# A split-precision down projection with rows stationary and its units dealt among the up projection's

## The chip, the cores and the metric

One Trainium2 chip; the kernel runs on 8 of its cores, which share nothing while they run. The time is that of the slowest core, in microseconds (us).

## What is computed

One hybrid layer: a gated short convolution and a gated DeltaNet in parallel, their merge through W_o, then a squared-ReLU MLP and the last RMSNorm. The change is in the last two lines of this:

```
mixed = sigmoid(gate_a) * y_a + sigmoid(gate_b) * y_b
h = x + mixed @ w_o                                             # 1024 -> 1024
f = square(relu(rmsnorm(h, norm2_g) @ w_up)) @ w_down           # 1024 -> 4096 -> 1024
y = rmsnorm(h + f, final_g)
```

Each core finishes 144 rows: 128 of the prompt (SEQ 1024 over 8 cores) and 16 of one running stream. D_MODEL is 1024, D_FF 4096, everything float32.

## The kernel before

Until the merge each core works on the prompt up to its own rows (projections, the chunked delta rule). That part is the same in both kernels.

**Units.** All weight matrices from the gates on are cut into units of 128 x 1024 floats (512 KB), listed in UNITS in the order in which TensorE takes them: 8 `wo`, then 32 `up`, then 32 `dn` (8 tiles of 128 outputs, each in 4 parts of 1024 inputs). A job is the accumulation of one output tile in one PSUM bank; `bank_of` gives the bank, `released` says which semaphore frees it.

**Split precision.** From `wo` on each matrix product is three fp32r products. A unit arrives in one of four ring slots (L575, on SyncE's queue, which waits on L574 until the unit four before it has been split). ScalarE rounds it to w_hi (L1285), VectorE or GpSimd subtracts to get w_lo (L1685, L1913; `lo_at` says which). There are NSPLIT = 6 buffers of either. `plan()` lists for each unit n first w_hi(n+5) and w_lo(n+5), then unit(n), and each engine follows that order.

**Products** (split_products). Weights are stationary, the activations move. `x[:, k]` holds 144 columns of high parts and 144 of low parts: L1004 multiplies w_hi by both (288 columns), L1005 w_lo by the high ones (144 columns). A unit is 8 such pairs. So outputs lie with features on the partitions and the rows of the batch along the free axis.

**Hidden rows.** After two up units ScalarE copies the second half of both results (L1344), VectorE adds (L1764) and squares the positive part (L1768), and one pair later ScalarE rounds it (L1353, the high part of `hidden`) and GpSimd subtracts (L1961, the low part).

**The norms.** The MLP's norm is applied behind the down projection: relu squared scales with the square of 1/rms, so f is the product times 1/(mean + eps), and h is multiplied by (mean + eps) once (L1777) so that both can be added before one scaling (L1783 to L1787). The mean comes from folded squares (L1957) and a product with ones (L1031). For the last norm ScalarE squares each finished tile (L1289), GpSimd adds them up (L1951), TensorE sums over the partitions (L1042, L1043), GpSimd takes the power -0.5 (L1965), VectorE puts it on a diagonal (L1795), TensorE spreads it over the partitions (L1050) and VectorE multiplies (L1800). Products whose result nobody reads stand between (L1055).

Of the kernel before, what the change touches and what calls it, by code (L numbers as in the profile page):

```python
# [30 lines left out]
P = 128  # L31
# [42 lines left out]
N_WARM = 3  # L74

def _unit_list():
# [3 lines left out]
    def add(kind, i):  # L82
        parts = 4 if kind == "dn" else 1
        for part in range(parts):
            units.append((kind, i, part, len(jobs)))
# [25 lines left out]
    for i in range(KD):  # L111
        add("dn", i)
# [44 lines left out]
OUT_PARTS = ((0, 5), (5, KD))  # L157
N_SPARE = (12, 8)
# [6 lines left out]
UP_BANKS = (0, 1, 4, 5, 6, 7, 2, 3)  # L165
UP_PAIRS = TF // 2
N_MIX = next(n for n, u in enumerate(UNITS) if u[0] == "wo")


def constants():  # L170
# [7 lines left out]
    return c  # L178

# [88 lines left out]
def build():  # L268
# [9 lines left out]
    y_t = dram("y_t", (P, KD, OWN), "ExternalOutput")  # L278
# [156 lines left out]
    def late(name, *shape, dt=F32):  # L435
# [14 lines left out]
    hf, hfsq, yy = late("hf", KD, OWN), late("hf_squares", KD, OWN), late("y_sb", KD, OWN)  # L450
    hfg = late("hf_gained", KD, OWN)
    hfsum = wo_t[:, 0, :]
    rr2, den2, h_den = late("mlp_scale", OWN), lo_t[:, 0, :], late("h_by_mean", KD, OWN)
    f_s, f_t = late("f_sum", OWN), late("f_scaled", OWN)
    diag_f = late("diag_f", OWN)
# [29 lines left out]
    mix_hi, mix_lo, part_act, hs_hi, hs_lo, sq_hid, hid_hi, hid_lo, f_sum, hfg_done = (  # L485
        sem(n) for n in ("mix_hi", "mix_lo", "part_act", "hs_hi", "hs_lo", 
                         "sq_hid", "hid_hi", "hid_lo", "f_sum", "hfg_done"))
# [17 lines left out]
    mlp_ssq, mlp_root, hf_done, hfsq_done, fin_ssq, fin_mean, fin_root, fin_diag, fin_bc, y_done_f, outs = (  # L505
        sem(n) for n in ("mlp_ssq", "mlp_root", "hf_done", "hfsq_done", "fin_ssq", "fin_mean", "fin_root",
                         "fin_diag", "fin_bc", "y_out", "outs"))
    h_folded, hf_folded, up_read = sem("h_folded"), sem("hf_folded"), sem("up_read")
# [13 lines left out]
                           UP_BANKS[(job - UP_JOB) % 8] if UP_JOB <= job < UP_JOB + TF else job % 4)  # L522
# [45 lines left out]
    with ps_es, nc.Block() as block:  # L568
        @block.sync
        def _(sp):  # L570
            def load_unit(n):
                m = slot_before(n)
                if m >= 4 and not in_a(n):
                    sp.wait_ge(*(lo_at[m] if m >= N_MIX else (unit_done, m + 1)))  # L574
                sp.dma_start(slot_of(n), w_units[n]).then_inc(loaded_at(n)[0], 16)  # L575
# [72 lines left out]
            a, b = OUT_PARTS[0]  # L648
            sp.wait_ge(y_done_f, 1)
            sp.dma_start(y_t[:, a:b, :], yy[:, a:b, :]).then_inc(outs, 16)  # L650
            sp.wait_ge(outs, 6 * 16)

        @block.tensor
        def _(pe):
# [304 lines left out]
            def unit(n):  # L959
                kind, i, part, job = UNITS[n]  # L960
                bank, first = bank_of(job), before(job)
# [6 lines left out]
                if n >= N_MIX:  # L968
                    split_unit(n, kind, i, part, bank)
                    return  # L970
# [16 lines left out]
            def split_products(n, kind, i, part, bank, k0, k1):  # L987
                hi, lo = sw_hi[(n - N_MIX) % NSPLIT], sw_lo[(n - N_MIX) % NSPLIT]
                for k in range(k0, k1):
# [4 lines left out]
                    elif kind == "up":  # L994
# [3 lines left out]
                    else:  # L998
                        x = hidc[:, 8 * part + k, :, :]
                        if i == 0:  # L1000
                            pe.wait_ge(hid_lo, (8 * part + k) // 2 + 1)
                    w = slice(k * P, (k + 1) * P)
                    first, last = k == 0 and part == 0, k == KD - 1 and (kind != "dn" or part == 3)
# [7 lines left out]
            def split_unit(n, kind, i, part, bank):  # L1011
# [15 lines left out]
                if kind == "dn" and i == 0 and part == 0:  # L1027

                    pe.wait_ge(h_folded, 3)
                    pe.wait_ge(*released[max(m for m in range(job_of["dn", 0]) if bank_of(m) == 4)])  # L1030
                    mm(ps[:, 4, 0:OWN], ones, hsq[:, 0, :], start=True, stop=True).then_inc(mlp_ssq, 1)  # L1031
                if kind == "dn" and part == 3 and i == KD - 1:

                    pe.wait_ge(hf_folded, KD - 2)
                    mm(ps[:, 5, 0:1], hfsum[:, 0:P], ones[:, 0:1], start=True, stop=False)
                    mm(ps[0:SLEN, 7, 0:1], hfsum[:, P:OWN], ones[:, 0:1], start=True, stop=False)

            def last_sums():

                d = KD - 1  # L1040
                pe.wait_ge(hfsq_done, KD)
                mm(ps[:, 5, 0:1], hfsq[:, d, 0:P], ones[:, 0:1], start=False, stop=True)  # L1042
                mm(ps[0:SLEN, 7, 0:1], hfsq[:, d, P:OWN], ones[:, 0:1], start=False, stop=True).then_inc(fin_ssq, 1)  # L1043

            def end():
                spare(N_SPARE[0])
                last_sums()
                spare(N_SPARE[1])
                pe.wait_ge(fin_diag, 2)
                mm(ps[:, 6, 0:OWN], ones, diag_f[:, :], start=True, stop=True).then_inc(fin_bc, 1)  # L1050

            def spare(count):

                for n in range(count):
                    mm(ps[:, 4, 0:2 * OWN], sw_hi[(NU - 1 - N_MIX) % NSPLIT][:, 0:P], hidc[:, n, :, :], start=True, stop=True)  # L1055
# [3 lines left out]
                    "gates": lambda n: gates3() if n == 4 else None, "end": lambda n: end(),  # L1059
# [7 lines left out]
        def _(act):  # L1067
# [219 lines left out]
            def finish(d):  # L1287
                act.wait_ge(hf_done, d + 1)
                fn(hfsq[:, d, :], hf[:, d, :], ACT.Square).then_inc(hfsq_done, 1)  # L1289
                nc.scalar.mul(hfg[:, d, :], hf[:, d, :], vec[:, V_FG + d:V_FG + d + 1]).then_inc(hfg_done, 1)  # L1290

            def end():
                a, b = OUT_PARTS[1]
                act.wait_ge(y_done_f, 2)
                nc.scalar.dma_start(y_t[:, a:b, :], yy[:, a:b, :]).then_inc(outs, 16)

            def unit(n):
# [36 lines left out]
                elif kind in ("wo", "up") or part == 3:  # L1334
# [11 lines left out]
                    def after(k):  # L1346
# [7 lines left out]
                        else:  # L1354
                            finish(k)
# [8 lines left out]
                elif kind == "dn" and part == 0 and i:  # L1364
                    finish(i - 1)
# [12 lines left out]
        def _(dve):  # L1378
# [318 lines left out]
            def unit(n):  # L1697
# [59 lines left out]
                elif kind == "up":  # L1757
# [8 lines left out]
                    if pair > 1:  # L1766
                        dve.wait_ge(hid_lo, pair - 1)
                    both(hid[:, pair % 2, :, :], up_s[:, :, :], 0.0, up_s[:, :, :], ALU.max, ALU.mult).then_inc(sq_hid, 1)  # L1768
                elif kind == "dn" and part == 0 and i == 0:

                    dve.wait_ge(mlp_ssq, 1)
                    scalar(den2[:, :], ps[:, 4, 0:OWN], 1.0 / D, EPS, ALU.mult, ALU.add).then_inc(mlp_root, 1)
                    dve.wait_ge(mlp_root, 1)
                    nc.vector.reciprocal(rr2[:, :], den2[:, :]).then_inc(mlp_root, 1)
                elif kind == "dn" and part == 2 and i == 0:
                    dve.wait_ge(mlp_root, 1)
                    tensor(h_den[:, :, :], hh[:, :, :], den2[:, None, :].to_broadcast([P, KD, OWN]), ALU.mult).then_inc(h_den_done, 1)  # L1777
                elif kind == "dn" and part == 3:
                    dve.wait_ge(unit_done, n + 1)
                    dve.wait_ge(h_den_done, 1)  # L1780
                    if i:
                        dve.wait_ge(hf_done, i)
                    tensor(f_s[:, :], ps[:, bank, OWN:2 * OWN], h_den[:, i, :], ALU.add).then_inc(f_sum, 1)  # L1783
                    dve.wait_ge(f_sum, i + 1)
                    tensor(f_t[:, :], ps[:, bank, 0:OWN], f_s[:, :], ALU.add).then_inc(dve_read, 1)
                    dve.wait_ge(*released[job])
                    tensor(hf[:, i, :], f_t[:, :], rr2[:, :], ALU.mult).then_inc(hf_done, 1)  # L1787

            def end():
                dve.wait_ge(fin_ssq, 1)  # L1790
                scalar(fm[:, 0:1], ps[:, 5, 0:1], 1.0 / D, EPS, ALU.mult, ALU.add).then_inc(fin_mean, 1)
                scalar(fm[0:SLEN, 1:2], ps[0:SLEN, 7, 0:1], 1.0 / D, EPS, ALU.mult, ALU.add).then_inc(fin_mean, 1)
                dve.wait_ge(fin_root, 1)
                dve.wait_ge(set_up, N_SET + 2)
                scalar(diag_f[:, 0:P], ident, fr[:, 0:1], None, ALU.mult).then_inc(fin_diag, 1)  # L1795
                scalar(diag_f[0:SLEN, P:OWN], ident[0:SLEN, 0:SLEN], fr[0:SLEN, 1:2], None, ALU.mult).then_inc(fin_diag, 1)
                dve.wait_ge(fin_bc, 1)
                dve.wait_ge(hfg_done, KD)
                for a, b in OUT_PARTS:
# [229 lines left out]
```

## Time and profile before

| | us |
|---|---|
| median of 2 runs | 456.94 (456.64 to 457.25) |
| the profiled execution | 458.07 |
| its slowest core, first to last instruction | 456.1 |
| the other seven cores | 450.1 to 455.4 |
| TensorE busy | 431.5 (95%) |
| VectorE, ScalarE, GpSimd busy | 313.0, 220.6, 109.3 |
| DMA | 72.35 MB, mean 159 GB/s |

The profile is of one execution on the slowest core. Matmuls are pipelined, so the time of one runs into the next; the distance between the starts of two is what one costs. In the names of tiles `ps` is PSUM, `w_ring` the ring of raw units, `hidden` the split hidden rows. A line such as L1004 is a line of the kernel before.

### The profile page before, as it was taken

To read this page: it belongs to the slowest core of one execution; us is meant where nothing else is said; L and a number is where in the kernel's file an instruction comes from. 1 tells how busy PE (TensorE), PEld (TensorE's weight loads), DVE (VectorE), ACT (ScalarE), POOL (GpSimd) and SP (SyncE) were. 2 spreads that over 40 slices of the span, in tenths; PEclk is the share of its full clock that TensorE was granted. 3 is DMA by queue.
4 is the path that set the end of the run, shared out by engine and by line. 5 is a ranking of instruction groups with operands and counts; after the bars stand their busy time and mean duration, and the time that the engine had idled before them with its cause. 6 is when DMAs were issued, how large, how long until landed. Compare 5 with 4: busy or idle time off the path is not lost.

```text
span 456.1 us, 10385 instructions; the slowest of 8 cores (450.1 to 456.1 us)
## 1 busy us (share of the span) xinstructions
PE 431.5 (95%) x3513; PEld 412.1 (90%) x3513; DVE 313.0 (69%) x577; ACT 220.6 (48%) x486; POOL 109.3 (24%) x161
## 2 busy tenths in 40 slices
PE   5899999999999999899999989899999999899995
PEld 2899999899999989898988888899999989899995
DVE  0894787789885887534444447778888888777662
ACT  2961333377774432423346234256576566565550
POOL 1001010032210457682000001022365553110110
PEclk9799999999999999999999999999999999899999
DMA  6921011101305587544222165668678777778741
GB/s 184 322 86 49 0 47 46 48 0 49 139 1 186 163 269 249 177 140 142 93 69 73 48 234 189 188 195 281 216 239 269 242 236 242 250 267 259 254 149 53
DMA packets 22063, 72.35 MB, mean 159 GB/s; under 512 B 2936, under 2 KB 4476, under 8 KB 22012
## 3 DMA queue, kind: packets, MB, share of 16 engines
q1 hardware_dynamic: 21436, 70.97, 47.3%
q10 hardware_dynamic: 576, 0.72, 0.4%
q8 instruction: 29, 0.48, 0.4%
q14 instruction: 22, 0.18, 0.1%
HBM read 70.51 MB, written 1.17 MB: 157 GB/s over the span
## 4 chain that ended last, share of the span: by engine, by line
PE 68%; DVE 11%; issue 7%; DMA 7%; ACT 4%; POOL 1%; DVEq 1%; SPq 0%; POOLq 0%; ACTq 0%
PE ps L1004 16%; PE ps L984 15%; PE ps L661 10%; PE ps L1005 6%; DMA w_ring<-w_units 5%; DVE acc L1528 3%; PE ps L978 3%; PE ps L882 2%; PE ps L867 2%; DVE w_lo L1685 2%; DMA x_raw<-x_t 2%; PE ps L894 2%; PE ps L668 2%; PE ps L784 2%; PE ps L780 2%
## 5 line engine op out<-in xcount | busy, mean ns | idle before, releaser
L1685 DVE TENSOR_TENSOR w_lo<-w_ring,w_hi 128x1024 fp32r<-128x1024 f32 x61 | 79.7, 1321 | 17.7 <-ACT w_hi L1285 17.3
L1285 ACT CAST w_hi<-w_ring 128x1024 fp32r<-128x1024 f32 x67 | 69.9, 1047 | 39.8 <-DMA w_ring<-w_units 30.6
L984 PE MATMUL ps<-xn,w_ring 128*128 128x144 f32 (+1 forms) x512 | 69.4, 294 | 1.3 <-DMA w_ring<-w_units 1.1
L984 PEld LDWEIGHTS ps<-xn,w_ring 128*128 128x128 f32 x512 | 66.1, 194 | 2.4 <-issue 1.8
L661 PE MATMUL ps<-x_hi,kv_hi 128*128 128x348 f32 (+1 forms) x192 | 63.8, 332 | 4.4 <-DVE x_lo L1405 4.3
L1004 PE MATMUL ps<-hidden,w_hi 128*128 128x288 f32 x256 | 64.4, 345 | 1.7 <-POOL hidden L1961 1.3
L1004 PE MATMUL ps<-h_scaled,w_hi 128*128 128x288 f32 x256 | 63.5, 337 | 1.9 <-POOL w_lo L1913 1.5
L661 PE MATMUL ps<-x_hi,kv_lo 128*128 128x348 f32 (+1 forms) x192 | 62.4, 325 | 0.0
L661 PE MATMUL ps<-x_lo,kv_hi 128*128 128x348 f32 (+1 forms) x192 | 62.4, 325 | 0.0
L1005 PE MATMUL ps<-hidden,w_lo 128*128 128x144 f32 x256 | 58.5, 234 | 0.0
L1005 PE MATMUL ps<-h_scaled,w_lo 128*128 128x144 f32 x256 | 55.4, 235 | 0.0
L1004 PEld LDWEIGHTS ps<-hidden,w_hi 128*128 128x128 f32 x256 | 48.7, 193 | 2.3 <-issue 2.3
L1005 PEld LDWEIGHTS ps<-hidden,w_lo 128*128 128x128 f32 x256 | 49.4, 195 | 0.0
L1004 PEld LDWEIGHTS ps<-h_scaled,w_hi 128*128 128x128 f32 x256 | 46.6, 189 | 2.8 <-issue 2.6
L1005 PEld LDWEIGHTS ps<-h_scaled,w_lo 128*128 128x128 f32 x256 | 47.2, 191 | 0.0
L661 PEld LDWEIGHTS ps<-x_hi,kv_hi 128*128 128x128 f32 x192 | 36.7, 191 | 7.0 <-issue 6.9
L661 PEld LDWEIGHTS ps<-x_lo,kv_hi 128*128 128x128 f32 x192 | 36.8, 192 | 0.0
L661 PEld LDWEIGHTS ps<-x_hi,kv_lo 128*128 128x128 f32 x192 | 36.8, 192 | 0.0
L1528 DVE SCALAR_TENSOR_TENSOR acc<-pre,vec,acc 128x1043 f32<-128x1043 f32 x24 | 33.3, 1388 | 3.5 <-ACT acc L1155 1.6
L1961 POOL TENSOR_TENSOR hidden<-hidden_sq,hidden 128x288 fp32r<-128x288 f32 x16 | 21.0, 1312 | 24.1 <-ACT hidden L1353 24.1
L1913 POOL TENSOR_TENSOR w_lo<-w_ring,w_hi 128x1024 fp32r<-128x1024 f32 x6 | 15.6, 2593 | 40.5 <-ACT w_hi L1285 35.8
L1640 DVE SCALAR_TENSOR_TENSOR s_chain<-s_chain,egl,ps 128x128 f32<-128x128 f32 x28 | 7.9, 342 | 17.9 <-PE ps L894 17.9
(283 smaller groups left out, 768.1 us busy)
## 6 DMA issues: line engine op xcount, KB each, us to landing
w_ring<-w_units SPq DMA_DIRECT2D x107, 512.0 KB, 4.8
x_raw<-x_t SPq DMA_DIRECT2D x7, 520.0 KB, 11.5
kv_raw<-w_kv SPq DMA_DIRECT2D x7, 512.0 KB, 3.5
w_over_a<-w_units SPq DMA_DIRECT2D x4, 512.0 KB, 5.8
kv_raw<-w_units SPq DMA_DIRECT2D x2, 512.0 KB, 4.0
x_res<-x_t SPq DMA_DIRECT2D x1, 576.0 KB, 4.4
w_over_hi<-w_units SPq DMA_DIRECT2D x1, 512.0 KB, 5.1
w_over_lo<-w_units SPq DMA_DIRECT2D x1, 512.0 KB, 6.5
```

The lines of the kernel that those rows point to most:

```text
L661: done = mm(ps[:, bank, 0:b - a], y[:, s, w], x[:, k, a:b], start=(k == 0 and n == 0), stop=(k == KD - 1 and n == 2))
L668: done = mm(ps[:, BA_BANK[g], 0:b - a], w8c[:, k, :], x[:, k, a:b], start=(k == 0 and n == 0), stop=(k == KD - 1 and n == 1))
L780: mm(ps[0:n, 7, h * P:h * P + n], gi[0:n, c % 2, h, 0:n], low[0:n, 0:n], start=True, stop=True)
L978: done = mm(ps[:, bank, m * OWN:(m + 1) * OWN], w(4 * m + k), ins[:, k, :], start=(k == 0), stop=(k == 3))
L984: done = mm(ps[:, bank, 0:wide], w(k), xn[:, k, NOWN - wide:NOWN], start=(k == 0), stop=(k == KD - 1))
L1004: whole = lambda: mm(ps[:, bank, 0:2 * OWN], hi[:, w], x, start=first, stop=last)
L1005: rest = lambda: mm(ps[:, bank, 0:OWN], lo[:, w], x[:, 0, :], start=False, stop=False, skip_group_check=True)
L1285: nc.scalar.copy(sw_hi[m % NSPLIT][:, :], slot_of(n)).then_inc(hi_act, 1)
L1528: both(acc[:, :], pre[:, f % 2, w:w + wide], cw(H + f, w), acc[:, :], ALU.mult, ALU.add).then_inc(conv_done, 1)
L1685: tensor(sw_lo[m][:, :], slot_of(n), sw_hi[m][:, :].bitcast(F32), ALU.subtract).then_inc(lo_dve, 1)
L1913: tensor(sw_lo[m][:, :], slot_of(n), sw_hi[m][:, :].bitcast(F32), ALU.subtract).then_inc(lo_pool, 1)
L1961: tensor(hidc[:, f, 1, :], hid[:, pair % 2, :, :], hidc[:, f, 0, :].bitcast(F32), ALU.subtract).then_inc(hid_lo, 1)
```

## The change

The down projection is turned round. A `dn` unit is now 128 rows of w_down by all 1024 outputs. The hidden rows of the 128 prompt rows are stationary (high and low part), the weights move, 512 columns a product, into two banks (ROW_BANK 4 and 5) that accumulate over all 32 units. The result has the batch rows on the partitions. The 16 stream rows are done in plain f32 from the raw unit in the ring (small_rows): GpSimd copies their hidden columns to `hid_s`, and four products with 16 stationary columns each fill one group of 32 array columns, each with 256 of the outputs, into bank 2. They run two units ahead of their unit (SMALL_LEAD), and SyncE waits for them before it refills the slot.

The order: after up unit i, for odd i above DOWN_LAG = 4, come the down units i-5 and i-4; so six up units, then two down and two up in turn, and the last four down units. Up jobs use four banks in place of eight. Every late w_lo is VectorE's; before, every sixth in the up projection was GpSimd's.

The norms: the mean is taken along with one more column each for the rows and the short rows (SSQ_AT); h x mean is added into the banks by products with the identity (H_AT). At the end ScalarE squares straight from PSUM with a sum along the free axis, GpSimd takes the power of a column and multiplies it with the MLP's scale, and VectorE and ScalarE scale the two halves and the short rows. Gains come with a new input `finals` (128 x 1408 floats), loaded after the tails.

```diff
-    for i in range(KD):
-        add("dn", i)
+        if i % 2 and i > DOWN_LAG:
+            for k in (i - DOWN_LAG - 1, i - DOWN_LAG):
+                units.append(("dn", 0, k, len(jobs) - i - 1 + TF))
+    for k in range(TF - DOWN_LAG, TF):
+        units.append(("dn", 0, k, len(jobs)))
+    jobs.append(("dn", 0))
...
+ROW_BANK, SMALL_BANK, COL_BANK, SMALL_LEAD = (4, 5), 2, 3, 2
+SSQ_AT, DEN_AT, H_AT, ADD_AT = 18, 21, 24, TF - 2
-UP_BANKS = (0, 1, 4, 5, 6, 7, 2, 3)
+UP_BANKS = (0, 1, 6, 7)
...
-        at_row, at_up = N_MIX + NSPLIT <= n < N_MIX + KD + AHEAD, N_MIX + KD + AHEAD <= n < N_MIX + KD + TF
-        e = lo_pool if at_row and n % 3 == 0 or at_up and n % 6 == 0 else lo_dve
+        at_row = N_MIX + NSPLIT <= n < N_MIX + KD + AHEAD
+        e = lo_pool if at_row and n % 3 == 0 else lo_dve
...
+                if m in DOWN_OF:
+                    sp.wait_ge(small_done, DOWN_OF.index(m) + 1)
                 sp.dma_start(slot_of(n), w_units[n]).then_inc(loaded_at(n)[0], 16)
...
+            def small_rows(n):
+
+                k = DOWN_OF.index(n)
+                pe.wait_ge(*loaded_at(n))
+                if k == 0:
+                    pe.wait_ge(h_done, KD)
+                pe.wait_ge(hid_lo, 2 * (k // 2 + 1))
+                rows_in = 32 if k == 0 else SLEN
+                x = hid_s[:, :, :].rearrange("p k t -> p (k t)")[:, k * SLEN:k * SLEN + rows_in]
+                for g in range(4):
+                    done = mm(ps[32 * g:32 * g + rows_in, SMALL_BANK, 0:QD], x, slot_of(n)[:, g * QD:(g + 1) * QD],
+                              start=(k == 0), stop=(k == TF - 1), skip_group_check=True, tile_position=(0, 32 * g))
+                done.then_inc(small_done, 1)
...
+                def rows_half(half, products):
+                    for m, (x, w) in enumerate(((0, hi), (1, hi), (0, lo))):
+                        if m in products:
+                            done = mm(ps[:, ROW_BANK[half], :], hidc[:, k, x, 0:P], w[:, half * HALF:(half + 1) * HALF],
+                                      start=first and m == 0, stop=last and m == 2, skip_group_check=True)
+                    return done
...
+                rows_half(0, (0, 1, 2))
+                rows_half(1, (0, 1, 2)).then_inc(unit_done, 1)
...
+                if k == H_AT:
+
+                    pe.wait_ge(h_den_done, 1)
+                    for d in range(KD):
+                        a = d % 4 * P
+                        mm(ps[:, ROW_BANK[d // 4], a:a + P], h_den[:, d, 0:P], ident, start=False, stop=False, skip_group_check=True)
+                    for d in (0, 2, 4, 6, 1, 3, 5, 7):
+                        g, a = d // 2, d % 2 * P
+                        mm(ps[32 * g:32 * g + SLEN, SMALL_BANK, a:a + P], h_den[:, d, P:OWN], ident, start=False, stop=False,
+                           skip_group_check=True, tile_position=(0, 32 * g))
...
+                act.wait_ge(sums_done, 2)
+                fn(f_sq[:, :], ps[:, ROW_BANK[0], :], ACT.Square, scale=rcol[:, 0:1], accum_out=f_ssq[:, 0:1]).then_inc(squared, 1)
+                act.wait_ge(sums_done, 3)
+                act.wait_ge(squared, 2)
+                fn(f_sq[:, :], ps[:, ROW_BANK[1], :], ACT.Square, scale=rcol[:, 0:1], accum_out=f_ssq[:, 1:2]).then_inc(squared, 1)
+                act.wait_ge(fin_root, 1)
+                act.wait_ge(gained, 2)
+                nc.scalar.mul(y_r[:, 0:HALF], y_r[:, 0:HALF], fr[:, 0:1]).then_inc(y_act, 1)
...
+                dve.wait_ge(squared, 2)
+                both(y_r[:, 0:HALF], ps[:, ROW_BANK[0], :], rcol[:, 0:1], fin[:, F_G:F_G + HALF], ALU.mult, ALU.mult).then_inc(gained, 1)
+                scalar(f_half[:, 0:1], f_ssq[:, 0:1], 1.0 / D, EPS, ALU.mult, ALU.add).then_inc(half_mean, 1)
+                dve.wait_ge(half_mean, 1)
+                dve.wait_ge(squared, 3)
+                both(fm[:, 0:1], f_ssq[:, 1:2], 1.0 / D, f_half[:, 0:1], ALU.mult, ALU.add).then_inc(fin_mean, 1)
+                dve.wait_ge(fin_root, 2)
+                both(y_r[:, HALF:D], ps[:, ROW_BANK[1], :], f_half[:, 1:2], fin[:, F_G + HALF:F_END], ALU.mult, ALU.mult).then_inc(y_done_f, 1)
...
+                        copy(hid_s[:, f, :], hid[:, pair % 2, :, P:OWN]).then_inc(hid_lo, 1)
...
                 pool.wait_ge(fin_mean, 2)
                 tensor(fr[:, :], fm[:, :], halfs[:, 0:2], ALU.pow).then_inc(fin_root, 1)
+                pool.wait_ge(fin_root, 1)
+                tensor(f_half[:, 1:2], fr[:, 0:1], rcol[:, 0:1], ALU.mult).then_inc(fin_root, 1)
```

## Rows read from the trace of the kernel before

**Rows 1.** The page: the span, and TensorE's granted clock in 40 slices
```profile
span 456.1 us, 10385 instructions; the slowest of 8 cores (450.1 to 456.1 us)
...
PEclk9799999999999999999999999999999999899999
```

**Rows 2.** The chain that ended last: start us, us, what
```profile
315.81 0.37 PE ps L1004
...
447.22 1.79 PE ps L1055 x12
```

**Rows 3.** Stages: us, then busy PE, PEld, DVE, ACT, POOL; clock; DMA share, GB/s
```profile
331.00:339.00 8.00, 8.00 (x67) 8.00 (x67) 6.56 (x8) 6.14 (x9) 4.89 (x3) 1.00 0.71 238
...
414.00:430.00 16.00, 16.00 (x134) 16.00 (x133) 10.25 (x13) 9.18 (x11) 1.73 (x2) 1.00 0.78 259
...
387.80:390.06 2.26, 0.92 (x7) 0.64 (x6) 0.52 (x3) 1.52 (x3) 1.26 (x3) 1.00 0.96 364
390.06:393.50 3.44, 3.44 (x16) 3.44 (x17) 2.98 (x4) 1.86 (x2) 0.01 (x1) 0.54 0.42 150
```

**Rows 4.** Timeline, TensorE in a unit: start us, us, engine, line, operation
```profile
384.92 0.34 PE L1004 MATMUL ps<-hidden,w_hi 128*128 128x288 f32 x1
...
387.61 0.34 PE L1004 MATMUL ps<-hidden,w_hi 128*128 128x288 f32 x1
```

**Rows 5.** TensorE's waits, 316 to 447 us: total, times, longest us
```profile
PE ps L1004 <- POOL w_lo L1913: 1.5, 2, 1.1
PE ps L1004 <- POOL hidden L1961: 1.3, 2, 1.1
```

**Rows 6.** Timeline, last product and the end
```profile
446.63 0.34 PE L1004 MATMUL ps<-hidden,w_hi 128*128 128x288 f32 x1
...
447.21 0.31 DVE L1783 TENSOR_TENSOR f_sum<-ps,h_by_mean 128x144 f32<-128x144 f32 x1 [3.71 <-PE ps L1004]
...
449.86 0.71 POOL L1965 TENSOR_TENSOR final_rsqrt<-final_mean,minus_half 128x2 f32<-128x2 f32 x1 [5.24 <-DVE final_mean L1792]
...
453.47 0.35 ACTq L1295 DMA_DIRECT2D y_t<-y_sb  x1
```

**Rows 7.** Timeline, key and value projection, first and last of nine products
```profile
99.80 0.32 PE L661 MATMUL ps<-x_hi,kv_hi 128*128 128x344 f32 x1
...
101.06 0.32 PE L661 MATMUL ps<-x_hi,kv_lo 128*128 128x344 f32 x1
```

**Rows 8.** The chain, plain f32 products of 128 columns
```profile
223.37 0.89 PE ps L894 x8
```

**Rows 9.** Timeline, TensorE on blocks of the array, recurrence
```profile
219.03 0.44 PE L800 MATMUL ps<-inv_t,minus_a 32*32 32x32 f32 x16
219.40 0.38 PE L882 MATMUL ps<-rhs,t_t 128*128 128x128 f32 x1
...
205.84 0.34 PE L811 MATMUL ps<-inner,inv 32*32 32x32 f32 x10
206.00 0.21 PE L814 MATMUL ps<-inv,inner 32*32 32x32 f32 x1
206.01 0.22 PE L811 MATMUL ps<-inner,inv 32*32 32x32 f32 x3
...
206.11 0.32 PE L814 MATMUL ps<-inv,inner 32*32 32x32 f32 x5
```

**Rows 10.** ScalarE's timeline, L1961 and w_ring by tile (ns, us), one load in the chain
```profile
347.02 1.05 ACT L1285 CAST w_hi<-w_ring 128x1024 fp32r<-128x1024 f32 x1 [0.34 <-DMA w_ring<-w_units]
347.98 0.42 ACT L1353 CAST hidden<-hidden_sq 128x288 fp32r<-128x288 f32 x1
...
L1961 POOL TENSOR_TENSOR hidden<-hidden_sq,hidden x16: 791/1320/1881, 328.8 to 389.1; 128x288 fp32r<-128x288 f32 x16
...
368.01 3.82 DMA w_ring<-w_units
...
DMA to landing us min/median/max: 3.1/4.8/8.9
```

More of the change, by code:

```diff
@@ L82, in add @@
     def add(kind, i):
-        parts = 4 if kind == "dn" else 1
-        for part in range(parts):
-            units.append((kind, i, part, len(jobs)))
+        units.append((kind, i, 0, len(jobs)))
         jobs.append((kind, i))
@@ L178, in constants, with finals @@
     return c
+def finals(gain):
+    i, j = np.arange(P)[:, None], np.arange(P)[None, :]
+    f = np.zeros((P, F_END), np.float32)
+    f[:, F_ADD:F_ADD + P] = (i % 32 < SLEN) & (i % SLEN == j % SLEN)
+    f[:, F_GS:F_GS + QD] = np.repeat(gain.reshape(4, QD), 32, axis=0)
+    f[:, F_G:F_END] = gain[None, :]
+    return f
 def plan():
@@ L960, in unit @@
                 kind, i, part, job = UNITS[n]
+                if kind == "dn":
+                    down_unit(n, part)
+                    if n + SMALL_LEAD in DOWN_OF:
+                        small_rows(n + SMALL_LEAD)
+                    return
                 bank, first = bank_of(job), before(job)
@@ L969, in unit @@
                     split_unit(n, kind, i, part, bank)
+                    if n + SMALL_LEAD in DOWN_OF:
+                        small_rows(n + SMALL_LEAD)
                     return
@@ L997, in split_products @@
                             pe.wait_ge(hs_lo, k + 1)
[L998 to L1001, printed above, removed]
                     w = slice(k * P, (k + 1) * P)
-                    first, last = k == 0 and part == 0, k == KD - 1 and (kind != "dn" or part == 3)
+                    first, last = k == 0, k == KD - 1
                     whole = lambda: mm(ps[:, bank, 0:2 * OWN], hi[:, w], x, start=first, stop=last)
@@ L1038, in last_sums @@
[L1038 to L1050, printed above, removed]
@@ new lines, in down_unit @@
+            def down_unit(n, k):
+                pe.wait_ge(*lo_at[n])
+                hi, lo = sw_hi[(n - N_MIX) % NSPLIT], sw_lo[(n - N_MIX) % NSPLIT]
+                pe.wait_ge(hid_lo, 2 * (k // 2 + 1))
+                first, last = k == 0, k == TF - 1
+                def rows_half(half, products):
[4 more added lines that the diff above has]
+                    return done
+                if last:
+                    rows_half(0, (0, 1, 2)).then_inc(sums_done, 1)
+                    rows_half(1, (0, 1, 2)).then_inc(sums_done, 1)
+                    return
+                rows_half(0, (0, 1, 2))
+                rows_half(1, (0, 1, 2)).then_inc(unit_done, 1)
+                if k == SSQ_AT:
+                    pe.wait_ge(h_folded, 3)
+                    mm(ps[:, COL_BANK, 0:OWN], ones, hsq[:, 0, :], start=True, stop=True)
+                    mm(ps[:, COL_BANK, OWN:OWN + 1], hsq[:, 0, 0:P], ones[:, 0:1], start=True, stop=True)
+                    for g in range(4):
+                        done = mm(ps[32 * g:32 * g + 32, COL_BANK, OWN + 1:OWN + 2], hsq[:, :, :].rearrange("p k t -> p (k t)")[:, P:P + 32],
+                                  ones[:, 0:1], start=True, stop=True, tile_position=(0, 32 * g))
+                    done.then_inc(mlp_ssq, 1)
+                if k == ADD_AT:
+                    pe.wait_ge(squared, 1)
+                    pe.wait_ge(res_in, 32)
+                    mm(ps[:, COL_BANK, OWN + 2:OWN + 3], fin[:, F_ADD:F_ADD + P], f_ssq[:, 2:3], start=True, stop=True).then_inc(sums_done, 1)
+                if k == H_AT:
[7 more added lines that the diff above has]
+                           skip_group_check=True, tile_position=(0, 32 * g))
@@ L1363, in unit, with small_squares @@
                         after(i)
-                elif kind == "dn" and part == 0 and i:
-                    finish(i - 1)
+                elif kind == "dn" and part == TF - 3:
+                    small_squares()
+            def small_squares():
+                act.wait_ge(mlp_root, 3)
+                act.wait_ge(small_done, TF)
+                fn(f_sq[:, 0:QD], ps[:, SMALL_BANK, 0:QD], ACT.Square, scale=rcol[:, 1:2], accum_out=f_ssq[:, 2:3]).then_inc(squared, 1)
             todo = {"rows": lambda n: rows_scale(), "turn": lambda n: turn_gates(), "conv": conv, "convo": conv_out,
@@ L1766, in unit @@
                     if pair > 1:
-                        dve.wait_ge(hid_lo, pair - 1)
+                        dve.wait_ge(hid_lo, 2 * (pair - 1))
                     both(hid[:, pair % 2, :, :], up_s[:, :, :], 0.0, up_s[:, :, :], ALU.max, ALU.mult).then_inc(sq_hid, 1)
-                elif kind == "dn" and part == 0 and i == 0:
+                elif kind == "dn" and part == SSQ_AT + 1:
                     dve.wait_ge(mlp_ssq, 1)
[L1772 to L1776, printed above, removed]
-                    tensor(h_den[:, :, :], hh[:, :, :], den2[:, None, :].to_broadcast([P, KD, OWN]), ALU.mult).then_inc(h_den_done, 1)
[L1778 to L1787, printed above, removed]
@@ L1789, in end @@
[L1789 to L1801 removed]
+                    scalar(den2[:, :], ps[:, COL_BANK, 0:OWN], 1.0 / D, EPS, ALU.mult, ALU.add).then_inc(mlp_root, 1)
@@ L1996, in unit_block @@
             return block(whole[kind], 2 * i * P, 2 * P, 0, WA)
-        return block(whole[kind], i * P, P, part * D if kind == "dn" else 0)
+        return whole["dn"][part * P:(part + 1) * P] if kind == "dn" else block(whole[kind], i * P, P)
     shared = {
@@ L2003 @@
         "table": constants(),
+        "finals": finals(np.asarray(final_g)),
     }
```

100 lines of the change are left out of this document (47 added, 53 removed).

## The prediction

> **What bounds the kernel now.** I read the page first. The span is 456.1 us and TensorE's clock is at full speed nearly everywhere [rows 1]; TensorE is busy in 95% of the span. The chain of waits comes next: the up and down projections run from 315.8 us to the last product at about 446.8 us, 131.0 us in all [rows 2]. The stages show TensorE busy for 16.00 of 16 us in the middle of the down projection while VectorE has 10.25 and ScalarE 9.18 [rows 3]. So there TensorE is the limit, at full clock, and nothing else is near it.
>
> One weight unit holds 8 pairs of products, 288 columns with the high part of the weights and 144 with the low part. In the timeline eleven pairs take 2.69 us (384.92 to 387.61), so 0.2445 each [rows 4], so a unit takes 1.96 us and 64 units take 125.2 us. The 5.8 us that are left are waits and clock. TensorE waits 1.5 us for a low part that GpSimd makes and 1.3 us for the hidden rows that GpSimd finishes [rows 5]. Behind the last of these waits, at the seam of up and down, the granted clock was 0.54 for 3.44 us, so 1.2 GHz for nearly all of it, in place of 2.4 [rows 3], and cost 3.44 x 0.46 = 1.6 us. The rest, some 1.4 us, is small. After the last product come 9.35 us of final norm, output and its landing (446.75 to 456.1) [rows 1, 6].
>
> **The down unit with rows stationary.** A new down unit is 128 rows of the hidden layer: 3 products for each half of the outputs, 6 products of 512 columns, 3072 in all, where the old unit had 16 products and 3456 columns. No row of before has 512 columns; the nearest is the key/value projection, nine products of 344 columns that start 0.158 us apart (99.80 to 101.06) [rows 7]. 344 columns at 2.4 GHz are 0.143 us, so a product costs 0.014 us beside its columns; in the pairs of 288 and 144 it was 0.245 - 0.180 = 0.065 for two. The bounds are 0.213 (columns alone) and 0.245 us (with half of 0.065). I take 0.213 + 0.014 = 0.227, by the row that is nearest in size, so a unit is 1.36 us (1.28 to 1.47), and 32 are 43.6 us in place of 62.6.
>
> **The 16 short rows.** They were 16 of 144 moving columns and cost 3 x 16 columns in 8 products, 0.16 us a unit. Now each unit has 4 products in plain f32, one for each group of 32 columns of the array, 256 columns long. Each f32 product is two instructions: 128 columns, x8, take 0.89 us [rows 8], so 0.11 us for each instruction, or two cycles a column. 256 columns are 0.213 us an instruction, 0.43 us a product. Four in parallel cost 0.43 us, one after another 1.71 us. What speaks for parallel: the 32x32 products of the recurrence. Of L811, which alternates between two blocks of the array, 16 instructions fill about 0.25 us; L814, at one block, has starts 0.03 us apart. L814 stands behind all of L811 in the program, yet it starts at 206.00, with three instructions of L811 behind it (206.01 x3) [rows 9]. And it shares its array rows with one block of L811, as the four column groups here do. So products on different blocks neither wait for each other nor keep the order of the program. I take 0.43 us.
>
> The array also changes its partition twice for each unit. Where 16 small instructions of L800 end, the last starts at 219.03 + 0.44 - 0.19 = 219.28 and the first full-size one at 219.40; 0.03 of the 0.12 us are its columns, so the change costs some 0.09 us, and I take as much for the way in [rows 9]. I take 0.19 for both, so 0.62 us a unit and 19.8 us for 32; the bounds are 0.43 and 1.9 us. "TensorEngine Tiling (Array Packing)" of the Trainium skill, section Key Properties, says that a change of tiling mode drains TensorE. The row agrees, with its 0.09 us; without a drain the 32 units would save 6 us.
>
> **Sum for TensorE.** 32 up units 62.6; down 43.6; short rows 19.8; H_AT adds h x mean, 8 f32 products of 128 columns (0.22 each, 1.8) and 8 on column groups (two rounds of 0.21, and 0.19), 2.4 together; the sums of squares 0.5. That is 128.9 us against 125.2 and 0.3 for the old mean: the new form costs TensorE 3.4 us more, as the short rows take more than the wider products give.
>
> **What the new order waits for.** The weights of a down unit stay in their ring slot until small_rows has used them, so SyncE loads unit n+4 only when the short rows of n are done, two units ahead of n. Call a period two up and two down units. ScalarE has w_hi(n+5) ahead of its work for unit n, in order. In each period, at the second up unit, that is the down unit whose load has just been issued, and the cast of the hidden rows for the next down pair is queued behind it, then GpSimd, then the short rows. This is a ring, one turn a period:
> short rows 0.43; from the end of a product to its reader 0.46 (446.63 plus 0.12 of columns, VectorE at 447.21) [rows 6]; load 3.8 (the load at 368.01, issued when little else was in flight, took 3.82; the median is 4.8, up to 8.9) [rows 10]; w_hi 0.96 until the cast starts (347.02 to 347.98), cast 0.43; GpSimd's subtraction 1.32 (0.79 to 1.88, beside VectorE's low parts) [rows 10] and its new copy of 32 columns, 0.35 by estimate (a quarter of the subtraction); four handovers between engines of 0.15, an estimate (TensorE's, which is the longest, took 0.24, 446.63 + 0.34 to 447.21). Sum 8.35, taken as 8.3 us. The load has few others beside it, as the three before it were issued together some 5.5 us earlier, so I take 3.8.
> TensorE's own work in a period is 2 x 1.96 + 2 x (1.36 + 0.62) = 7.88. It waits 0.42 us in each of 12 periods, 5.0 us; the 13th, with the h products, hides it. VectorE had 6.56 and ScalarE 6.14 of 8 us in the up projection with two pairs of hidden rows (331 to 339); a period has one pair and four low parts, so less; 2.1 MB in 8.3 us are 250 GB/s where 259 were moved [rows 3]: none is the bound. The finals (720 KB) go ahead of the unit loads at the first up unit; at 260 GB/s 2.8 us of transfers, of which I let 1.0 reach TensorE (0 to 2.8).
> What the change takes away: the four GpSimd low parts with their 1.5 us and the seam with 1.3 and 1.6 us; these are in the 131.0 and not in the new sum. Stretch after: 128.9 + 5.0 + 1.0 = 134.9, so 3.9 us longer.
>
> **The end.** From the last column: half 0 was ready 0.68 earlier, so its square (w_hi's 1024 elements a partition took 1.05, so 512 about 0.6) is under half 1. Square of half 1 0.46 to 1.15; mean and its addition to 1.6; GpSimd's power 0.71 to 2.45; the product with the scale 0.7 more, 3.2; VectorE's half 1 0.68 (144 elements took 0.31, so some 0.15 and one ns an element), 4.05; short rows 0.3; issues at 4.1 and 4.45; and 2.6 from the last issue to the end, as before (453.47 to 456.1) [rows 6]: 7.05 us. Before 9.35, so 2.3 us less (bounds 1.5 and 3.2). The product that spread the scale, the spare products, diag_f and the two parts of y_sb go.
> In all + 3.9 - 2.3 = + 1.6 us. The profiled execution took 458.1 us and the median is 456.9, 0.25% apart; the sum is made against the former (459.7 after) and I put the difference on the median: 458.5.
>
> **Rivals.**
> 1. The load lands at the median, 4.8. The ring is 9.3, TensorE waits 1.42 in 12 periods: 12 us more, 470.5. For it: most loads of before. Against it: those were mostly issued one behind the other, with two in flight; this one follows a pause.
> 2. The ring closes sooner than TensorE's work (GpSimd 0.8, load 3.5): 128.9 + 1.0 - 131.0 - 2.3 gives 453.5. With no cost for the change of partition 447.5, with products of 0.213 us 445: faster by over 2% only if these hold too. For it: loads of 3.5 and GpSimd at 0.79 do occur, but not mostly.
> 3. The slower side: the two f32 instructions of a product keep the order of the program, so that a group's second waits for its first and the next group starts only beside it. Five turns of 0.213 are 1.07, with the change of partition 1.26: TensorE needs 9.1 in a period and the stretch is 128.9 + 32 x 0.64 + 1 = 150.4, so 474. It decides the sign of a clear loss at 1.05 us for the short rows: the ring grows by one, TensorE by two of the excess, some 19 x 0.43 = 8 us (13 periods and the 6 last units). Against it are the starts of L814 [rows 9]. "TensorE: Matmul & The Clock Gate" of the Trainium skill, Part 3, states strict order of starts and ends for matmuls on tiles; that would be this case. The rows of L814 do not agree with it.
> 4. No parallel at all: 1.71 + 0.19, 1.28 more in 32 units, 41 us; stretch 170.9, less the end: 494.5.
> 5. The end does not shorten (the chain through two GpSimd operations and the third output costs what it saves): 461.
>
> Waits as long as 0.42 us in 8 do not lower the clock by what is seen: the clock fell only behind the 2.3 us stretch with 0.92 busy [rows 3]. If it fell in each period, rival 1 would be worse by 1.6 us a time.
>
> **Chances.** The forecast with rival 5 0.57 (452 to 463); rival 1 0.13; rival 2 0.13, a good half of it within 2%; rival 3 0.13; rival 4 0.04. Within 2% (about what a measurement of this kernel tells from no change, 9 us) are the forecast, most of rival 2 and a part of 1: 0.65; faster 0.07; slower 0.28. The range leaves out the fastest of rival 2 and the upper part of 3 and 4: 450 to 474.
>
> **What would show it.** Rows of 512 columns 0.227 apart (over 0.245 would cost 3 us); the four short products of a unit in 0.43 to 0.5 us with overlapping starts; TensorE idle ahead of small_rows of every other down unit, released by GpSimd's copy, 0.4 us each; loads of down units issued behind small_rows and landing in 3.8 us; no idle at lower clock at the seam; end 7 us after the last product. Wrong if the short rows take over 1 us, or if TensorE has no idle time between 322 us and the last down units.

## The result, and the profile after

The changed kernel takes 483.7 us (median of 11 runs), the kernel before beside it 458.0; the ratio is 1.055, 95% interval 1.052 to 1.058. It is slower by 25 us, where I had forecast 1.6 us and a range up to 474.

The page of the changed kernel, on its slowest core; the clock line answers [rows 1]:

```profile
span 482.2 us, 10301 instructions; the slowest of 8 cores (472.0 to 482.2 us)
...
PE 444.2 (92%) x3463; PEld 397.0 (82%) x3463; DVE 301.1 (62%) x559; ACT 218.6 (45%) x477; POOL 101.4 (21%) x167
...
PEclk9798999999999999999999999986999999799988
```

TensorE is no longer full from the merge on: 92% of a longer span, where before it was 95%. The same stages as in [rows 3], in the changed kernel (us, busy PE, PEld, DVE, ACT, POOL, granted clock, DMA share, GB/s):

```profile
316.00:323.00 7.00, 4.21 (x34) 4.07 (x32) 3.89 (x8) 1.84 (x5) 0.00 (x0) 0.88 0.74 279
323.00:331.00 8.00, 6.27 (x29) 5.97 (x27) 6.15 (x7) 6.58 (x10) 1.84 (x2) 0.50 0.38 131
331.00:339.00 8.00, 8.00 (x48) 5.97 (x47) 2.53 (x5) 1.36 (x3) 0.44 (x1) 0.75 0.30 80
...
363.00:371.00 8.00, 6.62 (x49) 5.57 (x48) 3.60 (x5) 3.78 (x5) 1.92 (x2) 1.00 0.69 246
371.00:379.00 8.00, 6.63 (x49) 4.93 (x49) 4.61 (x7) 3.77 (x5) 2.68 (x3) 1.00 0.77 257
...
411.00:419.00 8.00, 6.11 (x40) 5.25 (x39) 4.82 (x6) 4.75 (x6) 1.92 (x2) 0.87 0.61 209
419.00:427.00 8.00, 8.00 (x47) 6.16 (x46) 2.79 (x4) 2.58 (x4) 1.92 (x2) 0.71 0.67 233
...
459.00:467.00 8.00, 5.20 (x28) 2.86 (x21) 3.48 (x5) 3.05 (x5) 2.88 (x4) 0.85 0.27 93
467.00:475.00 8.00, 8.00 (x49) 4.72 (x49) 0.64 (x2) 0.56 (x2) 0.00 (x0) 0.93 0.00 0
```

Two things are to be seen. In the middle every engine has idle time, TensorE 1.4 us of 8, and no engine and not the transfers are full: this is a chain of latencies. And at the start, again from 417 us and once more from 464 us, the clock is at 0.5 (1.2 GHz) for a time behind a gap, as in this stretch of 2 us:

```profile
417.00:419.00 2.00, 2.00 (x9) 2.00 (x10) 1.88 (x3) 1.05 (x1) 0.00 (x0) 0.50 0.20 16
```

TensorE's waits, which answer [rows 5]:

```profile
PE ps L1064 <- POOL hidden_small L2011: 12.0, 10, 2.8
PE ps L1030 <- DVE h_scaled L1757: 2.8, 1, 2.8
PE ps L1030 <- DVE up_sum L1827: 1.7, 1, 1.7
```

The first row is the wait that I had described: the short rows (L1064) for GpSimd's copy of their hidden columns (L2011). The chain shows one turn of the ring (start us, us, what):

```profile
350.53 0.66 PE ps L1064 x8
...
351.26 4.05 DMA w_ring<-w_units
...
355.44 0.04 ACT w_hi L1341
...
355.62 0.78 issue
356.39 0.44 ACT hidden L1412
...
356.96 1.52 POOL hidden L2010
358.48 0.41 POOL hidden_small L2011
...
359.03 0.38 PE ps L1064
```

Short rows, the load of a slot they freed, w_hi (0.95, from 355.44 until the cast behind it starts), that cast, GpSimd twice, and the next short rows: 8.50 us. The links other than the load are 4.45 us, where I had 4.55. The next turns:

```profile
360.09 4.87 DMA w_ring<-w_units
...
368.69 0.66 PE ps L1064 x8
369.42 5.18 DMA w_ring<-w_units
...
378.33 0.66 PE ps L1064 x8
...
406.17 0.66 PE ps L1064 x8
406.91 5.70 DMA w_ring<-w_units
...
416.33 0.62 PE ps L1064 x8
```

From 350.53 to 416.33 there are seven turns, 9.40 us each. The loads of the ring take 4.05 to 5.70, 4.90 in the mean of the seven.

### The profile page after: what moved, and what is told of

Read it like the earlier page. It is cut to its first block, busy times and chain, and to the rows that moved or that the text cites. A ratio compares the mean times of both kernels' runs of the same rounds, so it can differ in the third digit from the quotient of the medians.

```text
span 482.2 us, 10301 instructions; the slowest of 8 cores (472.0 to 482.2 us)
## 1 busy us (share of the span) xinstructions
PE 444.2 (92%) x3463; PEld 397.0 (82%) x3463; DVE 301.1 (62%) x559; ACT 218.6 (45%) x477; POOL 101.4 (21%) x167
## 4 chain that ended last, share of the span: by engine, by line
PE 64%; DMA 16%; issue 6%; POOL 4%; DVE 4%; ACT 4%; SPq 1%; DVEq 0%; ACTq 0%; POOLq 0%
PE ps L684 20%; DMA w_ring<-w_units 14%; PE ps L1014 11%; PE ps L1078 4%; PE ps L1030 4%; PE ps L1064 3%; PE ps L1008 3%; POOL hidden L2010 2%; PE ps L905 2%; PE ps L890 2%; DMA x_raw<-x_t 2%; PE ps L917 2%; PE ps L1031 2%; PE ps L691 2%; PE ps L807 1%
## 5 line engine op out<-in xcount | busy, mean ns | idle before, releaser
L1030 PE MATMUL ps<-h_scaled,w_hi 128*128 128x288 f32 x256 | 74.5, 363 | 4.8 <-DVE h_scaled L1757 2.8
L1030 PEld LDWEIGHTS ps<-h_scaled,w_hi 128*128 128x128 f32 x256 | 52.1, 204 | 12.3 <-issue 11.7
L1031 PE MATMUL ps<-h_scaled,w_lo 128*128 128x144 f32 x256 | 57.9, 245 | 0.0
L1031 PEld LDWEIGHTS ps<-h_scaled,w_lo 128*128 128x128 f32 x256 | 51.1, 206 | 0.6
L2010 POOL TENSOR_TENSOR hidden<-hidden_sq,hidden 128x288 fp32r<-128x288 f32 x16 | 23.1, 1446 | 119.0 <-ACT hidden L1412 119.0
L1078 PE MATMUL ps<-w_hi,hidden 128*128 128x512 f32 x128 | 43.7, 423 | 0.0
L1078 PEld LDWEIGHTS ps<-w_hi,hidden 128*128 128x128 f32 x128 | 23.2, 195 | 12.7 <-issue 8.7
L1064 PE MATMUL ps<-w_ring,hidden_small 128*16 128x256 f32 (+1 forms) x256 | 21.3, 406 | 12.0 <-POOL hidden_small L2011 12.0
L1078 PE MATMUL ps<-w_lo,hidden 128*128 128x512 f32 x64 | 26.0, 406 | 0.0
L1064 PEld LDWEIGHTS ps<-w_ring,hidden_small 128*16 128x16 f32 (+1 forms) x256 | 4.6, 96 | 18.4 <-issue 16.0
```

The lines of the kernel that those rows point to most:

```text
L1030: whole = lambda: mm(ps[:, bank, 0:2 * OWN], hi[:, w], x, start=first, stop=last)
L1031: rest = lambda: mm(ps[:, bank, 0:OWN], lo[:, w], x[:, 0, :], start=False, stop=False, skip_group_check=True)
L1064: done = mm(ps[32 * g:32 * g + rows_in, SMALL_BANK, 0:QD], x, slot_of(n)[:, g * QD:(g + 1) * QD], start=(k == 0), stop=(k == TF - 1), skip ...
L1078: done = mm(ps[:, ROW_BANK[half], :], hidc[:, k, x, 0:P], w[:, half * HALF:(half + 1) * HALF], start=first and m == 0, stop=last and m == ...
L2010: tensor(hidc[:, f, 1, :], hid[:, pair % 2, :, :], hidc[:, f, 0, :].bitcast(F32), ALU.subtract).then_inc(hid_lo, 1)
```

## The experiments

All ratios are to the kernel before, run on the same chip.

**Finals late.** The 704 KB of `finals` are issued behind the last unit loads.

```diff
-                    sp.dma_start(fin[:, :], final_in).then_inc(res_in, 16)
+                if (kind, n) == ("unit", NU - 4):
+                    sp.dma_start(fin[:, :], final_in).then_inc(res_in, 16)
```

> The changed kernel with one line moved: the 720 KB of finals are issued behind the last unit loads instead of ahead of them at the first up unit. Theory start: the finals push one unit load to 8.9 us, TensorE idles 2.8 us near 320 us and then runs at half its clock for some 13 us; without them the start is as before, so 8 us less than the changed kernel, about 476 us (1.038 of the kernel before), and no slice at clock 0.5 between 316 and 336 us. Rival: the start would idle anyway, as the ring of waits catches up within two periods; then under 2 us less. The period of two up and two down units stays at 9.4 us in either case.

Measured: 1.044 (1.035 to 1.054), so 0.011 or 5 us less than the changed kernel's 1.055, with intervals that overlap by 0.002. The wait of 2.8 us for h_scaled fell to 0.3; the wait for up_sum stayed (2.4), and the clock still fell behind it (0.91 from 323, 0.73 from 331 to 347). That second cause of the low clock is the likely reason that the gain is smaller than expected.

**The order turned.** At each odd up unit the unit's own work goes ahead of the splitting of later weights.

```diff
-            steps += [w_hi(n + AHEAD - N_MIX), w_lo(n + AHEAD - N_MIX)]
-        steps.append(("unit", n))
+        first = UNITS[n][0] == "up" and UNITS[n][1] % 2 and UNITS[n][1] > DOWN_LAG
+        steps += [("unit", n)] + split if first else split + [("unit", n)]
```

> The changed kernel with the order of the steps turned at each odd up unit from 5 on: unit(n) comes ahead of w_hi(n+5) and w_lo(n+5), so the cast of the hidden rows no longer stands behind a cast of weights that waits for its load. Theory ring: the turn load, w_hi, cast, GpSimd, short rows, load is cut, the period falls from 9.4 us to TensorE's own 7.9, some 18 us less, about 466 us (1.016 of before), the start stays bad. Rival memory: the loads are slow because four units in a period is what the transfers give; then the period stays at 9 or above and the time within 5 us of the changed kernel. Rival clock: the loss is half clock after chance gaps; then the gain is only what gaps go.

Measured: 1.014 (1.008 to 1.021), 0.041 or 19 us less. TensorE is busy all the time again (about two periods in each of these stretches):

```profile
347.00:363.00 16.00, 16.00 (x120) 12.72 (x119) 10.93 (x11) 8.80 (x12) 3.23 (x4) 1.00 0.73 253
363.00:379.00 16.00, 16.00 (x120) 12.74 (x119) 11.56 (x14) 9.89 (x13) 5.93 (x7) 1.00 0.78 262
```

The period is 8.2 us, by the chain (the products of two down units):

```profile
360.27 2.99 PE ps L1078 x12
...
368.48 2.98 PE ps L1078 x12
```

The same units, loads and products, and only the order in queues changed. The loads issued from 345 to 380 us took 5.4 us in the median, as in the changed kernel, so it is the ring that is the cause, not the memory.

**Both edits.**

> Both edits together. Start and ring as separate causes add up: 8 and 18 us less, about 457 us, ratio to the kernel before 0.99 to 1.01. If the ring only hides behind the start or the other way, less than the sum of the two single gains.

Measured: 1.009 (1.005 to 1.013). The single gains were 0.011 and 0.041, together 0.046: they add up, within the intervals. TensorE still waited 2.4 us for up_sum and then ran at low clock (0.73 from 323 to 331), and 2.2 us for GpSimd's copy.

**DOWN_LAG 6 for 4**, one number in the changed kernel.

> The changed kernel with DOWN_LAG 6 for 4: each down pair comes one period later, so the hidden rows it needs were cast a period earlier, while ScalarE's order stays. Theory ring: the same gain as turning the order, 15 to 18 us, as the cast is no longer on the way from load to short rows; 466 us. Rival memory: no gain. If what helps in the turned order is only that ScalarE is freed sooner, this one gains less than 5 us.

Measured: 1.016 (1.008 to 1.024), the same as the turned order. The wait for GpSimd's copy is gone from the list, although ScalarE's order is the old one. So it is the cast on the way from load to short rows, and not ScalarE's order as such.

**Every odd up unit turned**, with finals late (`UNITS[n][1] > DOWN_LAG` left out of `first`).

> Finals late, and the turned order of steps at every odd up unit, also the first three. In the run with both edits TensorE still waited 2.4 us for up_sum near 326 us, as the up jobs have four banks in place of eight and VectorE's first sum stands behind low parts; the clock fell for some 10 us behind it. Theory banks: with the copy and the sum ahead of the splitting this wait goes and the clock with it, 4 to 6 us less than with both edits (1.009), so 0.996 to 1.001 of the kernel before. Rival: the wait moves to the weights, which are split later at the start; then no gain or a small loss.

Measured: 1.004 (1.001 to 1.007), 2 us less than with both edits, with intervals that overlap. The wait for up_sum is 1.3 us in place of 2.4, and the clock stays at 1.00 from 316 to 427 us. It is half of what was expected; the wait did not go altogether.

**Short rows in pairs**, on top of the last.

```diff
+                if n + SMALL_LEAD in DOWN_OF and DOWN_OF.index(n + SMALL_LEAD) % 2 == 0:
+                    small_rows(n + SMALL_LEAD)
+                    small_rows(n + SMALL_LEAD + 1)
```

> As the run before it, and the short rows of the two units of a pair are done one behind the other ahead of the pair, so the array changes its partition 16 times less each way. Theory: a set of short rows costs 0.75 us, of which 0.43 are columns and 0.2 the change there and back; so 16 x 0.2 = 3 us less, 0.990 to 0.995. Rival: the second set waits for its load, one unit sooner than before; then TensorE idles ahead of it and the time is the same or longer.

Measured: 0.997 (0.993 to 1.001), 0.007 or 3.3 us less than unpaired: 0.2 us for each of 16 changes there and back that went. The intervals overlap, but the trace has it too: two sets take 0.99 us in one piece, with 0.86 of columns, and a period that waits for nothing takes 7.86 us in place of 8.20.

**Short rows three units ahead** (SMALL_LEAD 3 in the changed kernel).

> The changed kernel with the short rows three units ahead in place of two: the ring slot is freed one unit earlier, and the hidden rows are wanted one unit earlier. Theory ring: one turn still goes from short rows over the load, w_hi, the cast and GpSimd back to the short rows, so the period stays at 9.4 us and the time within 3 us of the changed kernel (1.045 to 1.06 of before). Rival: the loads come too late for their own units; then a slot that is free one unit earlier gains 1 us or more a period, over 10 us in all.

Measured: 1.058 (1.052 to 1.065), no gain. To free the slots sooner does nothing, as the short rows then also want their hidden columns sooner; the wait for GpSimd's copy is 18.7 us on its slowest core.

**All up units first** (finals late, DOWN_LAG 32).

> Finals late and DOWN_LAG 32: all 32 up units first, then all 32 down units in their new form. Theory ring: no cast of hidden rows is wanted while down units load, so there is no ring and TensorE is busy in the down part, 32 x (1.37 + 0.75) = 68 us; with some waits in the up part (four banks, all low parts on VectorE) and the seam, 1.00 to 1.02 of before, so about as with both edits. Rival: dealing the units out is what keeps VectorE under TensorE; then the up part idles for over 5 us and this run is over 1.02.

Measured: 1.008 (1.005 to 1.011), the same as with both edits. Without any dealing out there is no ring; waits were 2.4 us for up_sum and 2.2 for h x mean. So dealing the units out brought nothing that these runs can tell (1.009 and 1.004 with the ring cut), and it was what made the ring possible.

**No low parts on GpSimd, in the kernel before** (`at_up` set to False).

> The kernel before with the last part of the change alone: in the up projection every low part is VectorE's, none GpSimd's. TensorE waited 1.5 us there for low parts of GpSimd, so 1 to 2 us less, 0.996 to 0.999. Rival: VectorE, busy in over 80% of the up part, becomes the one that is late; then 1.00 or above.

Measured: 0.994 (0.990 to 0.998), so this part of the change is good for 1 to 5 us by itself.

**Without the short rows.**

```diff
+                if 0 < k < TF - 1:
+                    mm(ps[0:rows_in, SMALL_BANK, 0:1], x, slot_of(n)[:, 0:1], start=False, stop=False, skip_group_check=True
+                       ).then_inc(small_done, 1)
+                    return
```

> The run with finals late and every odd up unit turned (1.004), with 30 of the 32 sets of short rows left out (one product of one column stands for each, so the 16 stream rows are incomplete). It prices the short rows. By the trace of the changed kernel a set takes 0.56 us and 0.15 more on the way in, less 0.06 for what stands for it: 30 x 0.65 = 19.5 us less, 0.960 to 0.965. Rival: without the sets something else (loads at 300 GB/s, VectorE) is the bound in a period of 6.9 us; then less than 12 us go.

Measured: 0.993 (0.989 to 0.997), only 0.012 or 5 us less than with them, where 19.5 was expected: the rival's number holds. What bounds the period is neither of the two that it named, but load and splitting in turn. TensorE idles for 0.6 to 1.7 us of most 16 us, and the chain runs through a slot of the ring without TensorE:

```profile
358.09 5.09 DMA w_ring<-w_units
...
363.32 1.06 ACT w_hi L1346
...
366.61 1.24 DVE w_lo L1753
...
367.98 5.47 DMA w_ring<-w_units
...
373.58 1.06 ACT w_hi L1346
...
374.73 1.24 DVE w_lo L1753
...
376.09 4.97 DMA w_ring<-w_units
```

Load 5.47, w_hi, w_lo and the handovers are 8.11 us for four units (367.98 to 376.09), against 6.9 of TensorE's work. The turn ahead of it was longer, as VectorE had other work ahead of w_lo. With four slots and a load of some 5 us, this chain bounds a period at some 8 us, however little TensorE has to do.

**Pairs and DOWN_LAG 6.**

> The run with short rows in pairs (0.997) and DOWN_LAG 6: the waits for GpSimd's copy, 2.4 us on its slowest core, go, as a pair is cast a period sooner. 0.990 to 0.994 of before. Rival: two more up units ahead of the first down unit lengthen the start, where four banks make TensorE wait; then 0.997 or above.

Measured: 0.991 (0.986 to 0.995). TensorE has no wait for GpSimd left. This is the one complete version of the new form whose interval lies below 1, by 4 us; 3 us of that is what the kernel before gains without GpSimd's low parts (0.994), so that the new down projection itself is not shown to gain anything.

**GpSimd's part of the ring made longer** in the changed kernel.

```diff
+                        nc.gpsimd.memset(y_r[:, :], 0.0).then_inc(padded, 1)
+                        pool.wait_ge(padded, pair + 1)
```

> The changed kernel with a memset of 1024 columns (1.0 to 1.6 us by the rate of GpSimd's memset of diag_f) ahead of GpSimd's copy of the short hidden rows, once for each pair. GpSimd is busy in a fifth of the span. Theory ring: its time stands in the ring, so each of 10 to 12 periods gets longer by the whole of it, 10 to 18 us more, 1.08 to 1.10 of before. Rival: only TensorE or the loads set the period; then nothing changes, 1.055.

Measured: 1.081 (1.071 to 1.090), 0.026 or 12 us more. GpSimd's memset on the slowest core, in the groups of instructions (busy us and mean ns of one; idle before):

```profile
L2012 POOL MEMSET y_rows_sb<- 128x1024 f32 x16 | 15.2, 950 | 0.0
```

and TensorE's wait for the copy, in the waits (us, times, longest):

```profile
PE ps L1065 <- POOL hidden_small L2014: 22.3, 11, 4.9
```

There are 16 copies, and TensorE waits for 11 of them; 0.95 us in each of the 11 is 10.4 us, and the wait went from 12.0 to 22.3. So an engine that is busy for a fifth of the span lengthens the kernel by most of what is added to it: 12 of 15.2 us.

## Why the prediction was wrong

The mechanism, a ring of waits, was right; three steps failed. The load in the ring was put at 3.8 us and took 4.90 in the mean. Half clock behind the waits was put at nothing and cost some 10 us. The start was given 1.0 us of waits and had 4.5, for the finals and for a wait that no step named. The terms of TensorE's own work were some 5 us too small besides.

**The new down unit: right but for its first product.** Products of 512 columns start 0.231 us apart (382.15 to 384.23 are nine), where 0.227 was forecast. Behind short rows the start is slower, so that the twelve products of a pair take 2.89 us (381.58 to 384.47) in place of 2.72. TensorE's timeline around a set of short rows in the changed kernel:

```profile
380.76 0.34 PE L1030 MATMUL ps<-h_scaled,w_hi 128*128 128x288 f32 x1
381.03 0.63 PE L1064 MATMUL ps<-w_ring,hidden_small 128*16 128x256 f32 x8
381.58 0.73 PE L1078 MATMUL ps<-w_hi,hidden 128*128 128x512 f32 x2
...
382.15 0.39 PE L1078 MATMUL ps<-w_lo,hidden 128*128 128x512 f32 x1
...
384.23 0.40 PE L1078 MATMUL ps<-w_lo,hidden 128*128 128x512 f32 x1
...
384.47 0.30 PE L1030 MATMUL ps<-h_scaled,w_hi 128*128 128x288 f32 x1
```

**The short rows: right in kind, 0.08 us too cheap a set.** Eight instructions of 0.213 us of columns take 0.55 us (381.03 to 381.58), so the four column groups do run side by side; in strict order, rival 3, they would need 1.07. With 0.15 on the way in (380.76 plus 0.12 of columns, to 381.03) a set costs 0.70 against 0.62. With the 0.17 of the down products, a period that waits for nothing is 8.20 us, not 7.88. That is some 5 us over the 16 pairs.

**The ring: right as a mechanism, and mis-sized in one term.** This is the step "load 3.8 (the load at 368.01, issued when little else was in flight, took 3.82 ...)". The ring's loads took 4.05 to 5.70, 4.90 in the mean; all other links summed to 4.45, where 4.55 was forecast. The period was 9.4 in place of 8.3, TensorE waited 12.0 us for GpSimd's copy in place of 5.0. I had taken the shortest kind of load of the trace for one that would occur in each period, on the ground that it follows a pause. It does, but the next loads are issued 2.4 to 2.7 us behind it. Rival 1, the median load of 4.8 and a ring of 9.3 us, was the case that came; I gave it 0.13 and a time of 470.5, and it lacked the clock. The load alone would have left the time inside the range; the clock and the start took it out.

**"Waits as long as 0.42 us in 8 do not lower the clock": the step that was left without a price.** The waits were not 0.42 but up to 2.8 us. The one that ends at 416.33 was 1.9 us (TensorE has 6.11 of 8 in that window), and the windows from 411 and from 419 have a clock of 0.87 and 0.71. Of the other waits between 339 and 459 us, up to 1.49 long, none had a lower clock behind it. In the windows shown above the clock below 1 costs 5.6 us up to 339 us and 4.5 later, some 10 in all (TensorE's busy time in each, by what its clock lacks). I had this price in hand from the seam of before, 1.6 us behind one wait [rows 3], and used it only for what went away.

**"Of which I let 1.0 reach TensorE": the finals.** They made the load issued at 310.66 land 8.89 us later, against 6.2 with the finals late:

```profile
310.66 8.89 DMA w_ring<-w_units
319.69 1.05 ACT w_hi L1341
...
321.98 0.37 DVE h_scaled L1757
322.48 0.58 PE ps L1030
```

ScalarE waited for it with w_hi and had the last h_scaled but one behind it in its queue, so TensorE waited 2.8 us, at a place with no slack, and then ran at 1.2 GHz. The step sized a transfer and not its position in an ordered queue. Finals late gave 5 us back.

**A wait that no step named.** With four banks in place of eight, the fifth up unit waits for the sum of the first pair (1.7 us here, 2.4 with the finals late). I had named the banks in the change and given them no line in the sum. The turned order for the first three pairs made it 1.3 us with no low clock behind it, for some 2 us of time.

**The 13th period hides it: wrong.** The h products (L1107) come ahead of the last ring turn, not beside it, and the short rows at its end waited 2.8 us:

```profile
450.35 1.78 PE ps L1107 x16
...
456.90 3.26 DMA w_ring<-w_units
...
463.89 0.62 PE ps L1064 x8
```

**The end: right.** The last product starts at 475.25 and its last column is 0.21 later. From there to 482.2 are 6.74 us, against 7.05 forecast and 9.35 before. The product with the scale on GpSimd took 0.19 us, not 0.7:

```profile
475.25 0.40 PE L1078 MATMUL ps<-w_lo,hidden 128*128 128x512 f32 x1
...
478.08 0.19 POOL L2017 TENSOR_TENSOR f_mean_half<-final_rsqrt,mlp_scale 128x1 f32<-128x1 f32 x1
```

**What was taken away** held too: the kernel before without GpSimd's low parts is 0.6% faster.

The whole on the slowest core: 5 us of TensorE's own work, 10.8 us of waits above the 6.0 forecast (16.8 with all) and 10 us of low clock make some 26. The stretch was 24.8 us longer than forecast and the end 0.3 shorter, so the span is 24.5 us above the one forecast (482.2 against 457.7). The last 1 us I did not take apart.

## What to carry to other kernels

When units of two stages are dealt out in turn, walk once around each loop of waits: what frees the slot, what loads it, and what stands behind that load in an in-order queue. If the work that frees the next slot is behind the load, its latencies add up each period, and neither fewer products nor an earlier release helps; a consumer that lags one period more, or the short work put ahead of the wait, does. Price the loads in such a loop at the median, and give half clock a price wherever the waits grow: here it followed waits of 1.9 and 2.8 us and cost about as much as the waits above the forecast did.

## What the runs showed of the hardware

Matmuls on the four column groups with all 128 array rows run side by side in plain f32, eight instructions of 256 columns in 0.55 us. "TensorE: Matmul & The Clock Gate" of the Trainium skill, Part 3, has the matmuls on tiles start and end in the order of the program. With the two instructions of a product side by side in the program, that would have taken 1.07 us by rival 3's working, and the trace does not agree. "TensorEngine Tiling (Array Packing)" of the Trainium skill, Key Properties, has a drain at each change of tiling mode; the trace agrees in that a change costs time: leaving out 16 changes there and back gave 0.2 us for each by the time, and 0.34 by the period in the trace.

Loads of 512 KB had a median of 4.8 us (345 to 380 us) and 5.1 (380 to 415 us) in the kernel before, and 5.4 and 5.7 in the changed one, though it moved no more bytes in a second there (246 and 257 against 259 GB/s). In one turn four loads are issued within 3.7 us from 360.09 on, and the next one at 369.42. The longer loads go with the dealing out of the units and not with the ring: from 345 to 380 us the median was 5.4 with the order turned, where the ring is gone, and 4.7 with all up units first. That bursts are the reason was not tried.
